# The last two levels of a triangular inverse as quarter blocks, their filler products, and two orders in a hybrid trunk kernel

### Which function is being tuned?

```
a = strictly_lower(einsum(k*beta, k) * decay)      # per chunk, per head, per direction
m = a + eye
u = triangular_solve(m, v*beta);  w = triangular_solve(m, k*beta*exp(gc))
per chunk: v_new = u - w @ s;  o = (q*exp(gc)) @ s + qk @ v_new;  s = s*exp(g_last) + k'.T @ v_new
```

### What was edited?

Levels 5 and 6 of the inverse compute only the blocks that a level adds. At level 5 that is one 32x32 block for each pair of quarters, at level 6 one 64x64 block. P5 is 20 products of 32x32 a head, D5 10 and E5 20; P6 and E6 are 10 products of 64x64 each. The blocks go to rooms X64, PS64 and PS5, all blocks of one direction together (`both_ways` gives the new order of AT and XT). Since the blocks are new, nothing is subtracted: DVE writes the negated product to its place. The masks of the two levels and POOL's multiplications with them go; the rooms are zeroed once a layer (at its first head), no longer at every head. POOL's small masks take two multiplications a level in place of three. The fillers of the inverse and of the state steps are placed anew: job 1 "b" and job 2 "a" behind and between the small levels, job 2 "b" wholly inside the two large levels, job 3 "a" and half of "b" in the first two state steps, the other half behind the last. In the convolution, ACT's `branch_high` comes before the spectra's copies, and DVE's scaling of the skip term before its multiplication of spectra, behind a wait for the transposed signal. The output projection runs four slices of its first tile before it asks for the second tile's weights.

```diff
-            def two_products(phase, layer, step, acts, ready):
+            def two_products(phase, layer, step, acts, ready, lead=0):
                 chains = []
+                def tile_over(t, ks):
+                    w, tile, fl_a, fl_b = chains[t]
+                    for k in ks:
+                        pe.wait_ge(ready[0], ready[1] + (k + 1))
...
                 for t in range(2):
                     w = parts(phase, t, layer, step)
...
+                    tile_over(t, range(lead))
+                for k in range(lead, KC):
+                    for t in range(2):
+                        tile_over(t, (k,))
...
+                    between = [((1, "b", 0, 2),), ((1, "b", 5, 7),), ((2, "a", 2, 4),), ((2, "a", 6, 8),)]
+                    behind = [((1, "b", 2, 5),), ((1, "b", 7, 8), (2, "a", 0, 2)), ((2, "a", 4, 6),), ()]
                     for lev in range(1, LOW):
...
                         small_products(f"P{lev}", AL32[lev % 3], X32)
-                        job("delta", 1, "b", L, hd, range(2 * (lev - 1), 2 * lev))
+                        filler(*between[lev - 1])
...
                         small_products(f"E{lev}", PS32, XT32)
-                        if lev == LOW - 1:
-                            mod_units("delta", (2, 3), L, hd)
-                        else:
-                            job("delta", 2, "a", L, hd, (range(0, 3), range(3, 6), range(6, KC))[lev - 1])
-                    for lev in range(LOW, NLEV):
...
+                        filler(*behind[lev - 1])
+                    mod_units("delta", (2, 3), L, hd)
+                    pe.wait_ge(x32_ready.sem, x32_ready.at(Q, LOW))
+                    ap, fl = f("P5")
+                    for c in range(5):
+                        for d in range(2):
+                            for one, other in quarters(d):
+                                m = pe.matmul(ap[rows_of(other), c * W32:(c + 1) * W32],
+                                              AT[rows_of(one), 5 * d + c, rows_of(other)],
+                                              X32[rows_of(one), 5 * d + c, :], start=True, stop=True)
+                    m.then_inc(fl, 1)
+                    filler((2, "b", 0, 2))
+                    pe.wait_ge(p5_ready.sem, p5_ready.at(Q, 1))
...
+                    filler((2, "b", 2, 4))
+                    pe.wait_ge(x64_ready.sem, x64_ready.at(Q, 1))
...
+                            m = pe.matmul(ap[rows_of(1 - d, 64), c * 64:(c + 1) * 64],
+                                          AT[rows_of(d, 64), 5 * d + c, rows_of(1 - d, 64)],
+                                          X64[rows_of(d, 64), c, :], start=True, stop=True)
...
+                    filler((2, "b", 4, 6))
+                    pe.wait_ge(p6_ready.sem, p6_ready.at(Q, 1))
...
+                    filler((2, "b", 6, 8))
...
-                    gap_half = [(2, "b"), (3, "a")]
+                    gap_half = [(3, "a"), (3, "b")]
...
-                    job("delta", 3, "b", L, hd)
+                    job("delta", 3, "b", L, hd, range(4, KC))
...
+                branch_high(0)
+                branch_high(1)
                 def spectrum_copied(phase, which):
...
                 spectrum_copied("hysin", FILTER_LAST)
-                branch_high(0)
-                branch_high(1)
...
+                        if lev == LOW:
+                            ap, fr = f("D5")
+                            for d in range(2):
+                                one, other = quarters(d)[d]
+                                m = ts(X64[rows_of(other), :, rows_of(one % 2)],
+                                       ap[rows_of(other), 0:5 * W32].rearrange("p (a b) -> p a b", a=5), -1.0, None, ALU.mult)
...
-                        for tap in () if hd == H - 1 else {1: (0, 1, 2), 2: (3, 4, 5), 3: (6, 7, 8), 4: (9, 10, 11), 5: (), 6: (12, 13, 14)}[lev]:
+                        for tap in () if hd == H - 1 else {1: (0, 1, 2), 2: (3, 4, 5), 3: (6, 7, 8), 4: (9,), 5: (10, 11), 6: (12, 13, 14)}[lev]:
...
+                dve.wait_ge(gvtok.sem, gvtok.at(L, 4))
+                for j in range(4):
+                    ts(ov[:, 8 + j, :], ov[:, 8 + j, :], pr("hy_d")[:, j:j + 1], None, ALU.mult)
                 dve.wait_ge(spec_ready.sem, spec_ready.at(L, 8))
```

More of the change, by code:

```diff
@@ L874, in late_product, with products @@
                     m.then_inc(unit_used, 1)
-            def products(phase, layer, step, acts, chunks=KC, ready=None):
+            def products(phase, layer, step, acts, chunks=KC, ready=None, lead=0):
                 if ready is not None:
-                    two_products(phase, layer, step, acts, ready)
+                    two_products(phase, layer, step, acts, ready, lead)
                 for t in range(0 if ready is None else 2, 4):
@@ L1098, in small_products, with filler @@
                         m.then_inc(fl, 1)
+                    def filler(*pieces):
+                        for q, half, a, z in pieces:
+                            job("delta", q, half, L, hd, range(a, z))
+                    between = [((1, "b", 0, 2),), ((1, "b", 5, 7),), ((2, "a", 2, 4),), ((2, "a", 6, 8),)]
+                    behind = [((1, "b", 2, 5),), ((1, "b", 7, 8), (2, "a", 0, 2)), ((2, "a", 4, 6),), ()]
                     for lev in range(1, LOW):
@@ new lines, in _ @@
+                    m.then_inc(fl, 1)
+                    filler((2, "b", 0, 2))
+                    pe.wait_ge(p5_ready.sem, p5_ready.at(Q, 1))
+                    ap, fl = f("D5")
+                    for c in range(5):
+                        for d in range(2):
+                            one, other = quarters(d)[d]
+                            m = pe.matmul(ap[rows_of(other), c * W32:(c + 1) * W32], XT32[rows_of(other), 5 * d + c, :],
+                                          PS5[rows_of(other), c, :], start=True, stop=True)
@@ new lines, in _ @@
+                    m.then_inc(fl, 1)
+                    ap, fl = f("E5")
+                    for c in range(5):
+                        for d in range(2):
+                            for one, other in quarters(d):
+                                m = pe.matmul(ap[rows_of(one), c * W32:(c + 1) * W32], PS5[rows_of(other), c, :],
+                                              XT32[rows_of(other), 5 * d + c, :], start=True, stop=True)
+                    m.then_inc(fl, 1)
+                    filler((2, "b", 2, 4))
@@ L1190, in _ @@
                         if step < 2:
-                            job("delta", *gap_half[step], L, hd, range(7, KC) if step == 0 else range(6, KC))
+                            job("delta", *gap_half[step], L, hd, range(6, KC) if step == 0 else range(3, 4))
                         if step == 0:
@@ L1680, in _ @@
                             silu(2, hd + 1)
-                        if step < 2:
-                            job("delta", *((2, "b"), (3, "a"))[step], L, hd)
+                        if step == 0:
+                            job("delta", 3, "a", L, hd)
                     table(ACT.Sqrt)
```

199 lines of the change are left out of this document (85 added, 114 removed).

### Where does the old version spend its time?

The page is one execution under the profiler, slowest core; times in us unless marked ns, Lnnn a source line. Parts: engine busy times, 40 slices in busy tenths (PEclk is TensorE's granted clock), DMA queues, the critical chain, the costliest instruction groups (busy, mean ns, idle before and its releaser), DMA issues.

```text
span 3055.8 us, 61001 instructions
## 1 busy us (share of the span) xinstructions
PE 2875.6 (94%) x24340; PEld 2679.7 (88%) x24340; DVE 1374.6 (45%) x2143; ACT 760.9 (25%) x1575; POOL 1400.6 (46%) x1154
## 2 busy tenths in 40 slices
PE   6988998999989899999999898899999899999997
PEld 6977887888969899999999887787798799999997
DVE  5056564555764532121351565456665654112114
ACT  2233342442231120000123343334412222101001
POOL 2475554333415534454545666533343254454543
PEclk9999999999999999999999999999999999999998
DMA  5222223433224112222321222232222331222222
GB/s 227 69 72 87 91 97 105 138 122 115 91 85 170 65 65 74 76 76 76 105 104 62 77 79 100 85 130 83 90 82 95 109 138 63 76 77 76 76 74 78
DMA packets 79874, 287.19 MB, mean 94 GB/s; under 512 B 8338, under 2 KB 8340, under 8 KB 77972
## 3 DMA queue, kind: packets, MB, share of 16 engines
q1 hardware_dynamic: 77760, 273.70, 26.4%
q10 hardware_dynamic: 1588, 9.10, 0.8%
q0 software_dynamic: 288, 1.05, 0.1%
HBM read 252.88 MB, written 30.93 MB: 93 GB/s over the span
## 4 chain that ended last, share of the span: by engine, by line
PE 76%; DVE 9%; issue 3%; DVEq 3%; DMA 2%; ACT 2%; POOLq 2%; POOL 1%; ACTq 1%; SPq 0%
PE ps_G L797 36%; PE ps_GPM L797 25%; PE ps_GPM L893 2%; DMA ring<-in_W 2%; DVE small L2311 2%; DVE big L2329 2%; POOLq L2576 1%; PE ps_M L1096 1%; PE ps_M L1122 1%; PE ps_M L1138 1%; PE ps_M L1350 1%; ACT big L1734 1%; DVE sc L2229 1%; POOLq L2574 1%; PE ps_M L1272 1%
## 5 line engine op out<-in xcount | busy, mean ns | idle before, releaser
L2573 POOL CAST w_hi<-ring 128x1024 fp32r<-128x1024 f32 x292 | 305.9, 1048 | 1437.7 <-PE ps_GPM L797 617.5
L2575 POOL TENSOR_TENSOR w_lo<-ring,w_hi 128x1024 fp32r<-128x1024 f32 x292 | 725.5, 2485 | 43.8 <-issue 1.6
L797 PE MATMUL ps_G<-x_hi,w_hi 128*128 128x320 f32 x1696 | 558.2, 329 | 61.0 <-POOLq L2576 34.1
L797 PE MATMUL ps_G<-x_hi,w_lo 128*128 128x320 f32 x1728 | 541.2, 313 | 1.8 <-issue 1.8
L797 PE MATMUL ps_G<-h_lo,w_hi 128*128 128x320 f32 x1568 | 490.5, 313 | 0.0
L797 PEld LDWEIGHTS ps_G<-x_hi,w_hi 128*128 128x128 f32 x1696 | 325.6, 192 | 77.1 <-POOLq L2576 37.1
L797 PEld LDWEIGHTS ps_G<-x_hi,w_lo 128*128 128x128 f32 x1728 | 331.5, 192 | 0.6 <-issue 0.6
L797 PE MATMUL ps_GPM<-room_o,w_hi 128*128 128x320 f32 x1248 | 324.2, 310 | 0.0
L797 PE MATMUL ps_G<-room_o,w_hi 128*128 128x320 f32 x1200 | 314.5, 312 | 6.7 <-DVE room_o L2013 6.7
L797 PEld LDWEIGHTS ps_G<-h_lo,w_hi 128*128 128x128 f32 x1568 | 301.2, 192 | 1.9 <-issue 1.9
L797 PEld LDWEIGHTS ps_GPM<-room_o,w_hi 128*128 128x128 f32 x1248 | 220.9, 189 | 0.0
(11 more groups left out here) (455 smaller groups left out, 5616.9 us busy)
## 6 DMA issues: line engine op xcount, KB each, us to landing
ring<-in_W SPq DMA_DIRECT2D x384, 512.0 KB, 3.5
big<-projected_tiles SPq DMA_DIRECT2D x12, 1280.0 KB, 7.5
projected_tiles<-big SPq DMA_DIRECT2D x40, 320.0 KB, 4.4
projected_tiles<-outs SPq DMA_DIRECT2D x32, 320.0 KB, 4.3
big<-in_MODS SPq DMA_DIRECT2D x4, 2048.0 KB, 21.1
big<-projected_tiles SPq DMA_DIRECT2D x18, 320.0 KB, 4.9
x<-in_X SPq DMA_DIRECT2D x2, 2560.0 KB, 10.3
big<-in_FWD ACTq DMA_DIRECT2D x2, 1632.0 KB
```

The costliest lines, as they stand in the source:

```text
L797: m = pe.matmul(ap, w[wi][:, k, n0:n0 + width], acts[ai][k][:, a:b], start=(k == 0 and i == 0), stop=(k == chunks - 1 and i == 2))
L2573: nc.gpsimd.tensor_copy(hi, raw)
L2575: nc.gpsimd.tensor_tensor(wlo[:, slot * UNIT:(slot + 1) * UNIT], raw, hi.bitcast(F32), ALU.subtract)
```

### How long did it take before?

| | us |
|---|---|
| timed runs, median of 3 | 3060.91 (3060.65 to 3061.16) |
| the profiled execution | 3057.61 |
| its span, first to last instruction | 3055.8 |
| DVE, ACT, POOL busy | 1374.6, 760.9, 1400.6 |

### What did the forecast say?

TensorE, busy 94% of 3055.8 us, was taken as the bound. Terms of -65, -27.7, +6, -14, +13, -16.6 and -7 sum to -111.3 from 3057.6; plus 3.3 gives 2950 us, range 2911 to 2996.

### Faster or slower?

The edit saved 2.9% of the run time.

Timed beside the kernel before, the changed kernel took 2972.18 us (median of 4 runs, 2968.66 to 2975.29) against 3060.78: a ratio of 0.9712 [0.9696, 0.9729], 88.6 us less. The forecast was 111 us less, 2950; the range of 2911 to 2996 holds the time. The profiled execution of after took 2968.66, 88.95 less than that of before.

The account below looks back on a forecast made before the run.

Parts of the forecast that it names:

- Step 1: Large levels of the inverse, eight heads: 11.9 us removed and 3.75 added a head, -65 us in all.
- Steps 2 and 3: Small levels: eight POOL waits before job 2 go, -27.7 us; new DVE waits, +6; less time at lower clock, -14.
- Step 4: Head's end: PE's wait for the normalisation rises from 0.34 to 2.1 us in six heads, about 1 in two; +13.
- Step 5: Convolution, two layers: DVE's chain starts 6.3 us earlier and has 1.94 less to do, -16.6 us.
- Step 6: Output projection, two layers: the first tile's four slices start before the second unit is split, -7 us.
- Mode changes: Rival, chance 0.09: about nine tiling mode changes in the new large levels cost 3.5 us a head, +28: 2978.
- The serial chain: Rival, chance 0.12: each of five large-level groups waits 1 us for ACT or DVE (+40), tap waits full (+11): 3001.
- the half clock: Rival, chance 0.03: PE's clock stays at half from first small level to the product with the inverse, +176: 3126.

Follow-up runs that it names:

- order_only: The kernel before with only the new order of the small levels' fillers: 3036.87 us, ratio 0.9949 to before.
- best: The changed kernel with job 3 "b" whole at the head's end, state copies at its start, bias of units 2 and 3 before the state updates: 2946.64 us, 0.9652.
- p_twice: The changed kernel with the four small P groups of each head issued twice: 3045.71 us, ratio 0.9981 to before.
- p_wide: The changed kernel with the small levels' P groups as 40 products of 32x64 instead of 80 of 32x32: 2939.52 us, ratio 0.9632 to before.
- long_twice: The changed kernel with the two filler slices between P and E of each small level issued twice: 2990.21 us, ratio 0.9791 to before.
- tail8: The changed kernel with all of job 3 "b" behind the last state step and "a" spread over the first two: 2960.86 us, ratio 0.9702 to before.
- spread: The changed kernel with one filler slice moved from behind each small group into its middle: 2978.80 us, ratio 0.9766 to before.

### Why was the prediction right in direction and 22 us too far?

**Step 1, the large levels: right, in part by errors that cancel.** -51.9 for -49.6. No copy between the five groups showed. P6 and E6 took 1.6 together for 2.2. Two slices between two groups take 1.07 us (373.51 to 374.58) for 0.88 among slices, 0.8 a head for the four pairs, where 0.2 was charged for the changes. The wait in front of the product with the inverse, 0.25 a head in the forecast, is none in six heads; two heads of layer 2 lost 3.6 and 1.3 us, most of it in that wait and in waits marked issue (1.2 and 0.6):

```profile
PE ps_M L1188 <- DVEq L2257: 2.9, 2, 2.4
```

**Steps 2 and 3, the small levels and their clock: the step that failed.** -20.0 for -35.7. The POOL waits went, as forecast, and the clock rose (0.86 to 1.00 in the third head). But the step reckoned with "PE through at 375.6" by adding the groups' own 0.89, then waits of 1.7 and 1.2 for DVE's transpose in front of P3 and P4. Those DVE waits all but vanish: 1.6 us in eight heads, less than the 5.8 in before. PE could not get through in that time for another reason: 5.4 blocks of instructions at about 3.7 us are 20 us a head, and that is what after, order_only and best all take. The number was in the earlier trace rows, as 9.8 us of "issue". The forecast took these waits as given, 2.4 a head, and even as cover for DVE's, of which it therefore charged only a third; more waits for instructions stand in its sum with nothing. In these two traces they grew by 15.9 (14.9 to 30.8), as much as the whole miss of 15.7. The rest: -27.7 for POOL, -4.2 for the transpose where +6 was charged, +1.9 for POOL's masks, not forecast, in one head, and some -6 that is left for the clock, for -14. So about 10 us charged too much for DVE and 8 us credited too much for the clock nearly cancelled, which is luck. The supply is a rate, not a fixed cost, and its waits grow as soon as others leave: p_twice and p_wide show this from both sides, and long_twice's half-hidden work fits a bound block by block.

**Step 4, the head's end: right in what it named, incomplete.** The tail's wait is 2.1 to 2.4 in six heads, total 12.9 for 2.4 before, and none in the two last heads, where about 1 was forecast (+13 in all forecast, +10.5 measured). What it left out: kq's first product waits 7.0 for the state's copies, which stand behind two taps of 1.9 us each (row 380.22 below) since the large levels became shorter than DVE's queue, and units 4 and 5 wait 4.1 more for a bias behind the state updates. best removes both.

```profile
379.10 0.99 DVE L2254 TENSOR_SCALAR outs<-ps_M 64x320 f32<-64x320 f32 x2
380.22 3.82 DVE L2110 SCALAR_TENSOR_TENSOR outs<-big,par,outs 128x642 f32<-128x642 f32 x2
```

**Not forecast:** R to the first small product grew by 7.6, all of it clock: 4.3 in three heads behind the tail's wait, as tail8 shows, and 3.3 in the layers' first heads, whose clock is 0.92 for 1.00. Their wait of 1.9 for POOL's split stood there before, too; why the clock falls behind it in after is open (in best it does in one layer and not in the other).

**Step 5: right in its wait, with one misreading.** -14.1 for -16.6. The eight records from 876.91 in the earlier trace rows are two spectra, four records each, so the first two were there only at the end of the eight, not at 878.7. In after, too, DVE starts behind all eight records (838.49 to 842.09), which, counted from the first of them, is 4.4 us earlier than before and not 6.3:

```profile
842.22 0.69 DVE L2493 TENSOR_TENSOR sc<-ps_M,big 128x512 f32<-128x512 f32 x1 [5.27 <-PE ps_M L1392]
```

**Step 6: right.** -5.7 of waits for -7. Timed alone, steps 5 and 6 give 9.4 and 11.

**The rivals.** Mode changes do cost, 0.34 there and back (spread), but the five new groups with their changes fit into the 7.2 us. The serial chain showed in two heads only, and the half clock not at all: the clock in the small levels rose, from 0.90 to 0.96 on the mean of eight heads.

### What carries over to other kernels?

Before a stretch of small instructions is made denser, count its instructions and divide by 256: if the blocks at the rate that the trace shows (here about 3.5 us) last longer than the work, fewer instructions help (p_wide) and longer work beside them comes at half its price (long_twice); the two other orders tried here (order_only, spread) put other costs in the place of what they removed. A wait that the profile puts down to "issue" in the middle of an independent group is to be held against the packets of the instruction queue, and read as a rate; one in front of a group can be another engine's, as in spread. And a stretch that gets shorter by as much as this one makes everything late that another engine does beside it: list that engine's queue up to the next product that needs it.

### What did the runs show of the hardware that I had not expected?

- PE's instructions arrive in packets of 16 KB, 256 instructions. PE goes on 1.2 to 1.6 us after a packet has landed, and two such stops one block apart are 3.3 us apart at the least (3.30 in p_twice, 3.33 in after), though 128 loads and products of 32x32 run in 1.3.
- A filler slice put into a group of 32x32 products costs 0.34 us beside its own time.
- A PE wait of 2.1 to 2.4 us at the head's end was followed by a granted clock of 0.91 to 0.94 and 1.1 to 1.6 us more in the next head's first stretch in 21 of 41 cases; a wait of 0.3 to 1.0 at the same place in none of 37.
